# Sliding-window attention of a streaming encoder step: the squares of the differential heads go from ScalarE to GpSimd

### Which function is being tuned?

```python
def rms_norm(x, g, eps):
    y = x * lax.rsqrt(jnp.mean(x * x, axis=-1, keepdims=True) + eps)
    return y * g

def diff_out(o, subln_g, layer):          # o: (B, S, 4 heads, 128)
    o = rms_norm(o, subln_g, SUBLN_EPS) * (1.0 - lambda_init(layer))
```

```python
s = einsum(q, k) * HEAD_DIM ** -0.5 + bias        # 16 chunks of 64 rows, 192 keys each
p = sink_softmax(s, sinks)
o = einsum(p, v)
```

### Which lines change?

The squares of the eight blocks are made by POOL as a product of the block with itself, as the last step of POOL's order in each item, behind the query copy and the weighting. ACT no longer has the step. The semaphores, the single buffer `squares` and DVE's sum are as before.

```diff
             def scale(g, r):
                 ...
                 pool.tensor_tensor(part, part, inv[item % 4][:, :, None].to_broadcast([P, AG, n]),
                                    ALU.mult).then_inc(scaled, 1)
 
-            unrolled(NCHUNK // 2, 2, [(0, place), (2, scale)])
+            def square_diff(g, r):
+                j = 2 * g + r
+                if g >= NORM:
+                    return
+                wait(pool, d_summed, j)
+                heads = diff_o[:, 4 * j:4 * j + 4, :]
+                pool.tensor_tensor(squares, heads, heads, ALU.mult).then_inc(d_squared, 1)
+
+            unrolled(NCHUNK // 2, 2, [(0, place), (2, scale), (0, square_diff)])
...
-            def square_diff(g, r):
-                j = 2 * g + r
-                if g >= NORM:
-                    return
-                wait(act, d_summed, j)
-                act.activation(squares, diff_o[:, 4 * j:4 * j + 4, :], ACT.Square).then_inc(d_squared, 1)
-
...
-            unrolled(NCHUNK // 2, 2, [(2, clear), (0, exponent), (3, store_o), (0, square_diff), (1, root_diff),
+            unrolled(NCHUNK // 2, 2, [(2, clear), (0, exponent), (3, store_o), (1, root_diff),
                                       (3, store_diff)])
```

### What did one profiled run look like?

How to read it: one execution, slowest core, us unless ns; L and a number is a source line. 1 busy time by engine, 2 the same in 40 slices (tenths; PEclk the granted TensorE clock), 3 DMA queues, 4 the chain that set the end, 5 groups by cost and what they waited for, 6 DMA issues and landing times. The chain is left out here.

```text
span 841.3 us, 13152 instructions
## 1 busy us (share of the span) xinstructions
PE 789.8 (94%) x5207; PEld 708.2 (84%) x5207; DVE 410.7 (49%) x985; ACT 333.9 (40%) x698; POOL 166.4 (20%) x153
## 2 busy tenths in 40 slices
PE   5999999999995989978799999998999998999998
PEld 5999999999993656655579998897999995698997
DVE  6653221201108989859973222232723427976453
ACT  6421111101103868869885344334521214652011
POOL 0121212212202000035325333222121200122220
PEclk9999999999999999979999999999999999999999
DMA  9032434213002000068026667760541100102311
GB/s 355 33 107 109 156 117 162 82 50 97 13 0 76 2 1 1 2 233 286 1 101 245 249 233 244 266 242 19 201 188 51 50 1 26 51 26 106 107 48 66
DMA packets 36425, 92.58 MB, mean 110 GB/s; under 512 B 4744, under 2 KB 14472, under 8 KB 34184
## 3 DMA queue, kind: packets, MB, share of 16 engines
q1 hardware_dynamic: 33488, 81.69, 27.2%
q10 hardware_dynamic: 2880, 10.11, 3.3%
HBM read 76.13 MB, written 16.58 MB: 110 GB/s over the span
## 5 line engine op out<-in xcount | busy, mean ns | idle before, releaser
L233 PE MATMUL in_acc<-in_x_hi,w_hi 128*128 128x384 f32 x216 | 75.4, 349 | 9.2 <-DVE in_x_lo L490 9.2
L234 PE MATMUL in_acc<-in_x_lo,w_hi 128*128 128x384 f32 x216 | 74.7, 346 | 0.0
L235 PE MATMUL in_acc<-in_x_hi,w_lo 128*128 128x384 f32 x216 | 74.6, 345 | 0.0
L233 PE MATMUL in_acc<-in_x_hi,in_w_hi 128*128 128x384 f32 x216 | 72.6, 336 | 0.0
L235 PE MATMUL in_acc<-in_x_hi,in_w_lo 128*128 128x384 f32 x216 | 72.2, 334 | 0.0
L234 PE MATMUL in_acc<-in_x_lo,in_w_hi 128*128 128x384 f32 x216 | 72.2, 334 | 0.0
L233 PE MATMUL mrg_acc<-mrg_a_hi,w_hi 128*128 128x384 f32 x192 | 65.7, 342 | 5.1 <-DVE mrg_a_lo L1872 3.6
L918 ACT ACTIVATE ahead_ring<-ahead_ring,diff_nmax 128x1024 f32<-128x1024 f32 (+7 forms) x64 | 49.0, 769 | 40.3 <-DVE diff_nmax L875 39.9
L234 PE MATMUL mrg_acc<-mrg_a_lo,w_hi 128*128 128x384 f32 x192 | 64.9, 338 | 0.0
L235 PE MATMUL mrg_acc<-mrg_a_hi,w_lo 128*128 128x384 f32 x192 | 64.7, 337 | 0.0
L233 PE MATMUL mrg_acc<-mrg_a_hi,mrg_w_hi 128*128 128x384 f32 x192 | 64.6, 337 | 0.0
(11 more groups left out here) (253 smaller groups left out, 1918.2 us busy)
## 6 DMA issues: line engine op xcount, KB each, us to landing
ahead_ring<-kb_cache SPq DMA_DIRECT2D x16, 1024.0 KB, 7.7
ahead_ring<-vb_cache SPq DMA_DIRECT2D x16, 1024.0 KB, 8.5
qo<-xT SPq DMA_DIRECT2D x15, 576.0 KB, 6.8
w_raw<-w_in SPq DMA_DIRECT2D x10, 512.0 KB, 3.6
plane<-w_in SPq DMA_DIRECT2D x9, 512.0 KB, 4.4
h_scratch<-qo SPq DMA_DIRECT2D x8, 576.0 KB, 3.8
plane<-h_scratch SPq DMA_DIRECT2D x8, 576.0 KB, 15.3
yT<-mrg_mix SPq DMA_DIRECT2D x7, 576.0 KB, 2.8
```

Source lines behind the costliest of these rows:

```text
L233: pe.matmul(out, w_hi, x_hi, start=start, stop=False)
L234: pe.matmul(out, w_hi, x_lo, start=False, stop=False)
L235: return pe.matmul(out, w_lo, x_hi, start=False, stop=stop)
```

### How long did it take before?

| | before |
|---|---|
| median of 3 runs | 842.05 us (840.3 to 842.63) |
| profiled execution, its own time | 843.07 us |
| its span in the trace | 841.3 us |
| PE busy | 789.8 us (94%) |
| DVE busy | 410.7 us (49%) |
| ACT busy | 333.9 us (40%) |
| POOL busy | 166.4 us (20%) |

### What was predicted before the run?

The prediction took a serial ring through POOL's order as the bound: 5.6 instead of 3.23 us an item, seven times 2.4 is 16.8, softened to about 15, put at 16.5; 842 plus 16.5 is 858.5 us, 8 in 10 between 854 and 866.

### What happened to the run time?

New time over old: 1.0297, so slower.

| | before | after |
|---|---|---|
| median | 841.6 us (4 runs, 840.3 to 842.6) | 866.0 us (4 runs, 865.5 to 868.2) |
| ratio | | 1.0297, 95% interval 1.0277 to 1.0317 |
| profiled execution, its own time | 843.07 us | 866.0 us |
| its span | 841.3 us | 864.2 us |
| ACT busy | 333.9 us | 330.5 us |

The account below looks back on a forecast made before the run.

Parts of the forecast that it names:

- The direction: Whole kernel: slower at a chance of 0.95, within 0.3% at 0.03, faster at 0.02.
- the mechanism: POOL's order: square j waits for DVE's sum of square j-1, holding up the query copy that PE's next scores need.
- a ring in series: First eight items: sum, square, copy and scores follow one another, 5.6 instead of 3.23 us, seven times 2.4, 16.8 us.
- The ring's length at the high clock: Per item: 3.06 us bias to sum, square 1.04, copy 0.40, scores 0.92, some 0.2 of hand-overs, together 5.6 us.
- the copies' lead: POOL's query copy ends 1.75 us before PE's scores; lost once, it softens the 16.8 us loss to about 15.
- two effects that were given no figures: A longer first item and a product dearer than estimated, both pushing the loss up from about 15 us.
- the 0.92 us of the scores: PE's scores in each item, counted at 0.92 us within the 5.6 us.
- a lower clock: PE, more idle, could get a lower granted clock; given as the reason for the longer upper side of the range.
- The product: POOL's added square of 512 columns, estimated at 1.04 us between weightings of 0.61 and 1.47 us.
- strongest case for the other side: Square fits POOL's idle 1.70 us, ACT's eight times 0.62 us come off: 837 us; faster was given 0.02.
- no engine was full: First eight items: engines pass work round at 3.23 us an item, none full; POOL idles 1.70 us before one weighting.
- The delay: The stage must end before the gates, where PE is 90% busy, so the loss reaches the end whole: 16.5 us.

### Why the direction was right and the size too small

The forecast was 858.5 us, 854 to 866; 866.0 was measured, at the very edge of the range and 7.5 above the likeliest case. The direction and the mechanism were right. The loss came out at 24.4 us instead of 16.5.

**Main cause.** The change puts a wait in POOL's fixed order at a place where work for the next item stands behind it. Square j may start only when DVE has summed square j-1, DVE does that last in item j, and behind the square stands the copy of the queries of item j+1, without which PE has no scores and DVE no bias. What was prefetched becomes a ring in series. A wait for the same sum in the same place, with the squares left on ACT, took 855.6 us, 13.9 us more than before; the products in the same place with two buffers, so that the wait is for the sum one item older, took 842.9 us, the same as before within the measurement (0.9986 to 1.0032). So the wait causes the loss, and the products only add their length to the ring.

**The ring's length at the high clock was right.** The forecast added up 3.06 us from the first bias instruction to the end of DVE's sum, 1.04 of product, 0.40 of copy, 0.92 of scores and 0.2 of hand-overs to 5.6 us an item. With PE kept busy by extra transposes, and so at the high clock, the ring took 5.56 us. The stage then lost 16.1 us, counted from its second item, and 17.2 us from its first scores to the gates, where 16.5 were forecast. That the total fits so well is partly luck: the forecast's sum went down to about 15 us for the copies' lead, and was put back to 16.5 for two effects that were given no figures.

**The term that failed is the 0.92 us of the scores.** It came from an item at the full clock. In the ring PE waited 0.9 to 3.7 us for the query copy ahead of each item's scores, its clock stood at 0.5, the lower of its two levels, 1.2 GHz, to about 395 us and again from about 403 to 412 us, and there scores took 1.65 us, so that an item took 6.2 to 6.4 us. The forecast named a lower clock as a reason for a wider range and left it out of the sum. The lower level was already to be seen in the kernel before: there too the clock was 0.58 on the mean between 364 and 376 us, and its scores took 1.65 us in items 2 and 3, before it came back. It should have been asked what would bring it back in a stage that keeps PE waiting. The extra transposes, 12 an item, gave back 4.4 us of measured time (866.0 to 861.6) and 4.6 us in the traces from the first scores to the gates. That is the larger part of the 7.5 us; most of the rest lies outside this stage and stays open (below).

The Trainium skill, "TensorE: Matmul & The Clock Gate", Part 1, says that the throttled state is the default and that activity releases it. The traces agree: between 376 and 396 us the clock is at 1.00 in the kernel before and in the changed one with extra transposes, and at 0.51 in the changed one without them.

**The product was priced right.** 1.04 us were estimated between two lengths of the weighting, and 1.038 us were measured. The Trainium skill, "GPSIMD Engine Reference", section 3.1, has 4497 ns for an addition of two inputs with 2048 elements of fp32; scaled to 512 that is an estimate of 1.12 us, 8% over the trace.

**Taking the squares off ACT brought no gain.** The forecast's strongest case for the other side (837 us) had ACT pace the items, so that eight times 0.62 us would come off; it was set aside only because the order of DVE closes the ring. With the squares on POOL one item later, where no ring forms, ACT had those squares less to do and the kernel took 843.8 us, 0.9996 to 1.0041 of before. The forecast held that no engine was full, but between 376 and 396 us of the kernel before ACT was busy for 18.5 us, DVE for 18.0 and PE for 17.7 of 20 us. So two other engines stood nearly as full as ACT, which would explain why relief of ACT alone was worth nothing; no run relieves ACT without giving POOL the products.

**The delay reached the end.** The forecast had it carry over whole into the gates, where PE is busy. The gates began 21.6 us later, and behind them the trace shows 1.3 us more.

**What stays open.** From the first scores to the gates the stage took 64.7 us before, 86.6 with the change, 81.9 with the extra transposes and 75.9 with the wait alone, so 21.9, 17.2 and 11.2 us more. The medians lie 24.4, 19.9 and 13.9 us above before, 2.5 to 2.7 us further in each case. No trace shows where these are lost. Outside that stretch one execution differs from another by as much: in the six traces the stage began between 361.8 and 364.2 us, and from the gates to the end it took 412.1 to 415.6 us. The parts of ring and clock are therefore good to some 3 us and not better.

### What carries over to other kernels?

Moving an operation to an idle engine brings along the operation's wait, and on an engine of fixed order everything behind it waits too: look at what stands next in that order, and whom it feeds. If the wait must be for the newest result, put the operation an item later or give it a second buffer; either made this change harmless (843.8 and 842.9 against 841.7 us), though not useful. When a change turns an overlapped stage into a serial one, work out its ring with matmuls at the lower clock as well as at the higher, as this stage, which kept PE waiting, stayed there for most of its first half.

### What had not been expected of the hardware

More work on PE made a kernel faster: 96 extra transposes, 12 in each of eight items, brought the changed kernel from 866.0 to 861.6 us; the granted clock rose from 0.51 to 1.00 between 376 and 396 us.
